# Projecting the two narrow keys ahead of the four index-query units in a hybrid decoder step

**Profile.** One profiled execution on the slowest core, in us unless ns is written; L12 is line 12 of the kernel. 1 busy time (PEld: TensorE's weight loads), 2 busy tenths in 40 slices (PEclk: granted clock), 3 DMA queues, 4 the chain that ended last, 5 costly groups with the idle time before them and its releaser, 6 DMA issues.

```text
span 626.3 us, 12928 instructions
## 1 busy us (share of the span) xinstructions
PE 618.8 (99%) x4738; PEld 603.2 (96%) x4738; DVE 415.3 (66%) x747; ACT 297.0 (47%) x484; POOL 133.8 (21%) x192
## 2 busy tenths in 40 slices
PE   7999999999999999999999999999999999999998
PEld 6999999999999999889889899999999999999998
DVE  5876656565555478699999849876656565664441
ACT  7645343444343346554645667455444343543330
POOL 1477776000011216663200000450000000000000
PEclk9999999999999999999999999999999999999999
DMA  8786676545544645744233326535454545456430
GB/s 318 281 263 222 219 227 214 174 132 183 182 156 156 201 125 185 232 128 154 70 134 100 104 68 203 172 126 174 153 179 142 184 149 172 154 163 207 161 109 19
DMA packets 34906, 104.79 MB, mean 167 GB/s; under 512 B 5936, under 2 KB 8624, under 8 KB 34864
## 3 DMA queue, kind: packets, MB, share of 16 engines
q1 hardware_dynamic: 30960, 98.88, 47.8%
q0 software_dynamic: 3616, 4.73, 2.7%
q10 hardware_dynamic: 288, 0.62, 0.3%
HBM read 100.23 MB, written 1.70 MB: 163 GB/s over the span
## 4 chain that ended last, share of the span: by engine, by line
PE 93%; DMA 2%; SPq 2%; POOL 1%; DVE 1%; issue 1%; ACT 0%; POOLq 0%; ACTq 0%
PE ps L1252 29%; PE ps L1254 28%; PE ps L1253 28%; PE ps L1380 2%; SPq L502 1%; PE ps L1451 1%; PE ps L1414 1%; DMA raw<-in_weights 1%; DMA kv<-kv 1%; PE ps L1493 1%; PE ps L1370 1%; DMA tmp<-kv 1%; DMA tmp<-qi 0%; PE ps L1261 0%; PE ps L1262 0%
## 5 line engine op out<-in xcount | busy, mean ns | idle before, releaser
L895 DVE TENSOR_TENSOR wlo<-raw,whi 128x1024 fp32r<-128x1024 f32 (+2 forms) x180 | 217.7, 1214 | 116.5 <-ACT whi L635 116.3
L1252 PE MATMUL ps<-nhi,whi 128*128 128x288 f32 (+1 forms) x944 | 282.7, 299 | 1.8 <-DVE nlo L919 1.7
L1253 PE MATMUL ps<-nlo,whi 128*128 128x288 f32 (+1 forms) x944 | 278.4, 295 | 0.0
L1254 PE MATMUL ps<-nhi,wlo 128*128 128x288 f32 (+1 forms) x944 | 277.6, 294 | 0.0
L635 ACT ACTIVATE whi<-raw 128x1024 fp32r<-128x1024 f32 (+2 forms) x180 | 181.0, 1029 | 120.6 <-PE ps L1254 113.2
L1252 PEld LDWEIGHTS ps<-nhi,whi 128*128 128x128 f32 (+1 forms) x944 | 176.6, 187 | 6.4 <-issue 5.4
L1254 PEld LDWEIGHTS ps<-nhi,wlo 128*128 128x128 f32 (+1 forms) x944 | 177.4, 188 | 0.0
L1253 PEld LDWEIGHTS ps<-nlo,whi 128*128 128x128 f32 (+1 forms) x944 | 176.9, 187 | 0.3
L1252 PE MATMUL ps<-hhi,whi 128*128 128x288 f32 x336 | 99.5, 296 | 0.0
L1253 PE MATMUL ps<-hlo,whi 128*128 128x288 f32 x336 | 99.1, 295 | 0.0
L1254 PE MATMUL ps<-hhi,wlo 128*128 128x288 f32 x336 | 98.8, 294 | 0.0
(11 more groups left out here) (188 smaller groups left out, 651.9 us busy)
## 6 DMA issues: line engine op xcount, KB each, us to landing
raw<-in_weights SPq DMA_DIRECT2D x164, 512.0 KB, 3.5
raw<-in_weights SPq DMA_DIRECT2D x16, 384.0 KB, 3.6
raw<-in_weights SPq DMA_DIRECT2D x4, 256.0 KB, 5.6
kt<-in_cache_kidx_a POOLq DMA_DIRECT2D x32, 32.0 KB, 3.1
kt<-in_cache_k_b POOLq DMA_DIRECT2D x16, 64.0 KB, 3.1
kt<-in_cache_k_a POOLq DMA_DIRECT2D x32, 32.0 KB, 2.8
vb_pg<-in_cache_v_b POOLq DMA_DIRECT2D x16, 64.0 KB, 3.3
cst<-in_constants SPq DMA_DIRECT2D x1, 948.0 KB, 9.6
```

Of the source, the lines that this page charges most:

```text
L895: nc.vector.tensor_tensor(wlo[:, v % NU, 0:nk, 0:w], raw[:, v % NR, 0:nk, 0:w], whi[:, v % NU, 0:nk, 0:w].bitcast(F32), ALU.subtract).then ...
L1252: nc.tensor.matmul(out[0:w, 0:N], h, hi, start=start and i == 0, stop=False)
L1253: nc.tensor.matmul(out[0:w, 0:N], h, lo, start=False, stop=False)
L1254: ins = nc.tensor.matmul(out[0:w, 0:N], l, hi, start=False, stop=stop and done is not False and i == len(ks) - 1)
```

**Starting point.**

- time, median of 3 runs: 628.47 us (626.84 to 628.61)
- the profiled execution's own time: 627.92 us
- its span in the profile: 626.3 us
- TensorE matmul busy: 618.8 us (99%)
- VectorE busy: 415.3 us (66%)
- ScalarE busy: 297.0 us (47%)
- GpSimd busy: 133.8 us (21%)
- granted TensorE clock: 1.00
- TensorE's share of the chain that ended last: 93%

**Task.**

```python
x += 0.5 * swiglu(rms(x))                     # FFN 1
h = rms(x)
qa, ka, va, qi, ki, wi, qb, kb, vb, ga, gb = split_cols(h @ w_in)
qa, ka, qb, kb = (rope(rms_norm(t)) for t in (qa, ka, qb, kb))
qi, ki = rope(qi), rope(ki)                   # index queries and key: no norm
score = sum_h wi[h] * relu(qi[h] @ ki.T / 8)  # indexer, picks the top keys of each query
oA = softmax(qa @ ka[sel].T / 8) @ va[sel]    # one key head of 64 for 8 query heads
oB = softmax(qb @ kb.T / 8) @ vb              # two key heads
x += (sigmoid(ga) * (oA @ w_up_a) + sigmoid(gb) * (oB @ w_up_b)) @ w_out
x += 0.5 * swiglu(rms(x))                     # FFN 2
```

**Change tried.** The unit with `ka` and `ki` becomes unit 0 of the projection, and the index queries become units 1 to 4. The order of all other units stays. TensorE's averaging of the squares, and ScalarE's root, stand in slot 2 for this unit (they stood in slot 5, one behind its unit in slot 4); those of `kb` stay in slot 6. VectorE's reciprocal for this unit stands in slot 2, behind the weight split. The copy of the keys (`keys_apart`) is issued behind load 16 and no longer behind load 17, and `keys_twice`, with its wait for `keys_apart`, behind load 17 and no longer 18. The first logits wait for the rotation of the second index-query unit, and step 2 for that of the fourth.

```diff
--- before.py
+++ after.py
@@ -146,9 +146,9 @@
         units.append((KB, sum(w for w, _ in cols), [(0, P, 0, KB, sum(w for w, _ in cols[:i]), w, "w_in", 0, at)
                                                     for i, (w, at) in enumerate(cols)]))
 
+    project((HD, ka), (HD, ki))
     for m in range(4):
         project((P, qi + m * P))
-    project((HD, ka), (HD, ki))
     project((P, kb_))
     project((P, vb))
     project((HD, va), (HEADS, wi))
@@ -181,8 +181,9 @@
 
 
 
-U_QI, U_KAI, U_KB, U_VB, U_VW, U_QB, U_QA, U_GATE, U_END = 0, 4, 5, 6, 7, 8, 12, 16, 32
+U_KAI, U_QI, U_KB, U_VB, U_VW, U_QB, U_QA, U_GATE, U_END = 0, 1, 5, 6, 7, 8, 12, 16, 32
 NORMED = [U_KAI, U_KB]
+NORM_SLOT = {2: U_KAI, 6: U_KB}
 SCALED = NORMED + list(range(U_QB, U_QA + 4))
 LAST_QUERY = {U_KB: 0, U_QB + 3: 1, U_QA + 3: 2}
 ROTATED = [u for u in range(U_GATE) if u not in (U_VB, U_VW)]
@@ -327,7 +328,7 @@
         wexp = new("wexp", [P, 2, NS_TOK])
         assert here[0] <= nc.sbuf_usable_end, (here, nc.sbuf_usable_end)
         ps = [ctx.enter_context(nc.psum_tensor(f"ps{i}", [P, 512], F32)) for i in range(8)]
-        zloc = ([qi[:, i, :] for i in range(4)] + [kv[:, i, :] for i in (0, 2, 3, 4)]
+        zloc = ([kv[:, 0, :]] + [qi[:, i, :] for i in range(4)] + [kv[:, i, :] for i in (2, 3, 4)]
                 + [qb[:, i, :] for i in range(4)] + [qa[:, i, :] for i in range(4)])
         KT_OF = {IDX: 0, MOBA: 1, DSA: 2}
         Q_OF = {IDX: qi, MOBA: qb, DSA: qa}
@@ -384,7 +385,7 @@
         dve_chain, pool_chain = [sem(s) for s in "dve_chain pool_chain".split()]
 
         LOOP_UNITS, LOOP_PAIRS = 12, 6
-        KEYS_AFTER = 17
+        KEYS_AFTER = 16
         SWAP_AFTER = 10
         ROWS_AFTER = 26
         SWAP_INC = 16 * P // HALF_HD
@@ -823,8 +824,8 @@
                 if u == 0:
                     preload(ACT.Sqrt)
                     root(1)
-                if u - 1 in NORMED:
-                    i = index_among(u - 1, NORMED)
+                if u in NORM_SLOT:
+                    i = index_among(NORM_SLOT[u], NORMED)
                     act.wait_ge(zms_done, i + 1)
                     if i >= N_ROOTS:
                         act.wait_ge(z_final, index_among(NORMED[i - N_ROOTS], ROTATED) + 1)
@@ -1154,10 +1155,12 @@
                     nc.vector.tensor_tensor(zloc[u][0:w], bank[0:w, 0:N], rstd[0:w, :], ALU.mult).then_inc(z_ready, 1)
                 else:
                     nc.vector.tensor_tensor(gates[:, u - U_GATE, :], bank[:, 0:N], rstd[:], ALU.mult).then_inc(z_ready, 1)
-                if u - 2 in NORMED:
-                    key_inverse_rms(u - 2)
+                if u - 1 in NORM_SLOT and NORM_SLOT[u - 1] != U_KAI:
+                    key_inverse_rms(NORM_SLOT[u - 1])
                 if u:
                     split_lo(vp + u + AHEAD)
+                if NORM_SLOT.get(u) == U_KAI:
+                    key_inverse_rms(U_KAI)
                 for m in STEPS_OF_SLOT.get(u, []):
                     if step_kind(m - 2)[1] < 2:
                         outputs_lo(m - 2)
@@ -1346,7 +1349,9 @@
                     pe.wait_ge(tok_ready, 3)
                 if i == 0 and form == 1:
 
-                    pe.wait_ge(z_final, index_among({IDX: U_KAI, MOBA: U_QB + 3, DSA: U_QA + 3}[kind], ROTATED) + 1)
+                    pe.wait_ge(z_final, index_among({IDX: U_QI + 1, MOBA: U_QB + 3, DSA: U_QA + 3}[kind], ROTATED) + 1)
+                if m == 2:
+                    pe.wait_ge(z_final, index_among(U_QI + 3, ROTATED) + 1)
                 if form == 2:
                     pe.wait_ge(qz_ready, 2 * (kind + 1))
                     pe.wait_ge(pages_in, PAGE_DMAS)
```

**Predicted.** TensorE, busy for 99% of the span, was taken to bound the kernel. A new wait of 2.5 us less the removed key wait of 1.3 us gave +1.2 us: 629.7 us, between 628.0 and 631.4.

**Outcome.** Slower: a run takes 0.68% more time than it did.

The changed kernel took 632.15 us (median of 5 runs, 630.87 to 632.32), the kernel before 627.06 us beside it (5 runs): a ratio of 1.0068, with a 95% interval of 1.0054 to 1.0083. By that ratio, which is not the quotient of the two medians, it is slower by about 4.3 us (0.0068 times 627.06); the medians lie 5.1 us apart. The forecast was 629.7 us with a range up to 631.4, from 628.47 us for the kernel before (the median of its first three runs); the time lies above it, and the loss of 0.68% is more than the 0.3% inside which the forecast put it.

A forecast was written before the change was run, and what follows sets the result against it.

The forecast's parts named there:

- the 0.3%: Whole kernel: bound for counting the time as the same, chance 0.65; 0.05 for faster, 0.30 for slower.
- The wait: TensorE, slot 2 behind unit 2: stands about 2.5 us for the key squares, due at 227.5 us instead of 225.0.
- The sum: TensorE's path: +2.5 us of standing less 1.3 us of key wait gives +1.2 us, 0.2% of the time.
- The gain of 1.3 us: First logits: keys projected first are copied early, so TensorE's wait for the copied keys goes, -1.3 us.
- The way to a slower end: SyncE holds the block queries' first swap about 2 us longer, VectorE passes 1 to 2 us to TensorE: 631.3 us.

The follow-up runs named there:

- the run at full clock: Changed kernel with 20 spare matmuls added on TensorE in slot 2 ahead of the averaging of the key squares: 631.04 us, ratio 1.0066.

**Why it came out slower than forecast.**

The change costs about 4.3 us, ratio 1.0068 (1.0054 to 1.0083). The main cause is that TensorE stands 2.5 us in slot 2 of the projection for the squares of the keys, and then runs for some 3 us at half its clock, which costs another 1.5 us. In two traces of the changed kernel the wait is 2.5 us; a wait of 2.4 us put at the same place into the kernel before made that 0.6% slower. The wait is not the only thing that binds there: the rotations behind the projection have become late too, as the last two points say.

- **The wait was forecast, place and size.** The forecast said that TensorE, in order, would stand about 2.5 us for a square which can come only when VectorE has finished the reciprocal of the tokens' RMS and evicted the key unit. It stood 2.48 us, from 225.2 to 227.7 us.
- **The sum lacked a term: what the standing does to the clock.** The forecast let the matmuls behind the gap run at their usual 0.13 us. They started 0.24 us apart for 3 us, at a granted clock of 0.50 (1.2 GHz), which cost 1.5 us: 15 matmuls took 3.74 us, and 2.20 us in the run at full clock. With spare matmuls in the gap the clock stayed at 1.00. The Trainium skill, "TensorE: Matmul & The Clock Gate", section "Part 1: The HAM clock gate", says that a monitor of how busy TensorE is sets its clock; the traces agree, with 0.50 behind the gap and 1.00 with the gap filled.
- **The gain of 1.3 us was read from one execution and counted in full, and its reason failed.** The forecast said that the keys, projected first, would be copied early, and that the first logits would then not stand 1.3 us for the copy. In the changed kernel the copy was issued at 250.39 us, before at 250.42: late swaps stand ahead of it on SyncE's queue. The wait did go, but the logits themselves came 3.0 us later (258.30 us, before 255.34). Without that delay they would have been due at about 254.0 us (an estimate: 33.44 us behind the averaging of the token squares, as in a trace without any wait), and the copy had landed by 254.37; so the order of the units by itself may have left a wait of some 0.3 us. In a second trace of the kernel before, the logits did not stand at all. Against that trace the change has nothing to give back: 2.64 us of standing, 1.54 of lower clock and 0.11 in the averaging make 4.3 us. Against the first trace a part of the delay falls into the old wait, and the difference is 2.9 us.
- **The way to a slower end that the forecast named** was that SyncE would hold the swaps of the block queries, and VectorE pass the delay on, because it must see the key copy land first. The first swap of the block queries did start 3.2 us later (255.56 us, before 252.34), but in the changed kernel no wait of TensorE came behind it. The late swaps bind in another way. The unit with the keys now heads a row of rotations that share two swap buffers, and each swap waits for the rotation two before it. The third swap starts 16.9 us behind the averaging of the token squares (237.53 - 220.59), 13.5 before (233.99 - 220.52).
- **Hence the wait is not mended where it shows.** With the averaging moved one slot later, the wait of 2.5 us moved to the averaging of the first block queries and the kernel took 632.40 us, no less. With four swap buffers as well it took 628.38 us, ratio 1.0013 (1.0004 to 1.0023). So the early wait also covers time that the late rotations would cost anyway; both parts together make nearly all of the loss.

What is left of that last kernel's loss, about 0.8 us (0.0013 times 627), is only partly told: 0.6 us is a wait at the averaging of the second key, in a stretch where VectorE is busy without a break. What an earlier copy of the keys is worth by itself stays open: it came earlier only in that kernel, 27.5 us behind the averaging of the token squares (249.35 - 221.83), and no run changed it alone. Nor does a run show what four buffers give without the move of the averaging.

**What to carry to other kernels.**

When an in-order engine gets a step earlier in its program, follow the step's input back to its source in the row of before, and charge the standing and also what the clock does behind it. If one wait is removed and the time stays, read the chain again: the next consumer of the same late producer may be waiting in its place. A gain that rests on one wait of about a microsecond behind a DMA needs a second trace before it is counted in full. And a transfer that stands earlier in its queue is not yet issued earlier: what is ahead of it in the queue may have become later by as much.

**What the runs showed of the hardware.**

- TensorE's clock fell to half behind a stand of 2.4 to 2.5 us (2.48 us in both traces of the changed kernel, 2.37 with the wait put into the kernel before, 2.47 with the averaging moved by a slot), and stayed at 1.00 behind the stand of 1.3 us in the first trace of before:

```profile
253.00:257.00 4.00, 2.69 (x21) 2.25 (x21) 1.61 (x2) 2.44 (x5) 2.53 (x5) 1.00 0.67 204
```

- The length of the stand alone did not settle it at the start of the program: behind a stand of 1.71 us that ended at 7.06 us, the first trace of before kept a clock of 1.00; behind one of 1.67 us that ended at 7.47 us, the second fell to 0.50. First trace, then second:

```profile
9.00:12.00 3.00, 3.00 (x25) 3.00 (x24) 3.00 (x8) 2.78 (x6) 0.00 (x0) 1.00 1.07 431
```

```profile
9.00:12.00 3.00, 3.00 (x14) 3.00 (x14) 3.00 (x7) 3.00 (x6) 0.00 (x0) 0.50 1.04 423
```

- Times of one kernel spread by more than a microsecond without any change: at the start some executions run a dozen matmuls or more 0.24 us apart and others almost none, in the changed kernel and in the one before alike (first traces of both: at most one; second traces: 12 in the changed kernel, 14 in the one before). The averaging of the token squares started 220.5 to 222.3 us into the span.
